# First block's two feed-forwards: the input norm's factor leaves the rounded rows and comes in at the gate and at the output

## The chip, the cores and the metric

The kernel runs on one core of a Trainium2 chip. The metric is the device time of one execution in microseconds (us); lower is better. Engines are named as the profile names them: PE is TensorE's matmul side (PEld its weight loads), DVE is VectorE, ACT is ScalarE, POOL is GpSimd, and SP is the engine whose queue issues the DMAs.

## The reference

The program is two transformer blocks in sequence over one batch of 512 tokens of width 1024, all in float32. The change touches only the two feed-forwards of the first block. Cut to them:

```python
def _rmsnorm(x, g):
    y = x * lax.rsqrt(jnp.mean(x * x, axis=-1, keepdims=True) + NORM_EPS)
    return y * g

def _swiglu(x, w_gate, w_up, w_down):
    return (jax.nn.silu(x @ w_gate) * (x @ w_up)) @ w_down

# first block (one layer), D_FF = 2816
f = _swiglu(_rmsnorm(x, ffn1_pre_g), ffn1_w_gate, ffn1_w_up, ffn1_w_down)
x = x + 0.5 * _rmsnorm(f, ffn1_post_g)
...                                        # attention branches, gates, w_out
x = x + _rmsnorm(merged @ w_out, mix_post_g)
f = _swiglu(_rmsnorm(x, ffn2_pre_g), ffn2_w_gate, ffn2_w_up, ffn2_w_down)
x = x + 0.5 * _rmsnorm(f, ffn2_post_g)
# second block (two layers) follows; its modulation vectors are silu(c) @ ada_w
```

The factor s = rsqrt(mean(x²) + eps) is one number per token. With G and U the two products of the rows x·g without it, the feed-forward is silu(s·G) · (s·U) @ w_down, which equals s · ((silu(s·G) · U) @ w_down).

## The kernel before

**Layout.** Everything is kept transposed: features on the 128 partitions, the 512 tokens along the free axis. x is 8 tiles `x[:, k, :]` of 128 x 512 (k = 0 to 7). Every float32 product is made of three matmuls in the rounded format: the operand is split into a high part (rounded copy) and a low part (the rest), and `pe_tile` (lines 242 to 244) multiplies high·high, high·low and low·high. For the rows of x the parts are `hh` (h_hi) and `hl` (h_lo), for weights `whi` and `wlo`.

**Weights.** All weights stream in chunks of 128 output features, 512 KB each: `sp_stream` issues the DMA into one of four `raw` slots, `act_hi` on ACT makes the high part (L217, four slots), `pool_stream` on POOL subtracts it to make the low part (L226, two slots, so the low part of chunk n waits until chunk n-2 is multiplied), then PE multiplies the chunk (24 matmuls). ACT has one queue in program order, in which `act_hi` of chunk n+2 stands between the other work of chunk n (`AHEAD = 2`).

**Feed-forward.** `FeedForward` has 11 passes of four chunks each for the up part: chunk 0 and 2 of a pass are gate columns, 1 and 3 the matching up columns, into banks 0 to 3. In ACT's queue a pass reads: `act_hi` of chunk 2, silu of bank 0 (L851), `act_hi` of chunk 3, rounding of the first hidden tile (`ahi0`, L854), and the same for the second half with the next pass's first two chunks. DVE multiplies silu with the up bank (`mul`, L870) and makes the low part of the hidden tile (`alo`, L872). The down part has 2 x 12 chunks; its results are copied from the banks to `f` (L880). The first two chunks of the first pass are multiplied together by `pe_two`: tile k of chunk 0 as soon as `hh[k]`, `hl[k]` are there, and tile k of chunk 1 three tiles later.

**The norm in front (`n1` before the first feed-forward, `n3` before the second).** ACT squares the 8 tiles (`rms_act`, L284); PE sums each over its partitions with a matrix of ones (`rms_pe`, L293, into bank 7); ACT takes the root (L286), DVE the reciprocal (L305), PE spreads the factor over the partitions into bank 6 (L299); `pre_dve` multiplies x, gain and factor (L326), ACT rounds to `hh` (L335), DVE subtracts to get `hl` (L329), and then `pe_two` begins. Before `n3` comes the norm `p2` of the mixer's output, whose `post_dve` writes t (L314) and the new x (L316), tile by tile.

**Also in these stretches.** `Modulation` (`ada`) computes the second block's modulation vectors on DVE during the feed-forward: four products of 128 x 1024 per pass (L789) with a DMA each, issued on SP's queue behind the fourth weight chunk of the pass; the DMA of product j waits for product j-2, so SP cannot issue the next pass's weights before DVE has done products 0 and 1.

Of the kernel before, what the change touches and what calls it, by code (L numbers as in the profile page):

```python
# [134 lines left out]
class Machine:  # L135
# [45 lines left out]
    def sp_stream(self, sp, s, arrays, layer=0, part=None, after=None, each=None):  # L181


        def one(i, j):
# [10 lines left out]
            if each is not None:  # L195
                each(j)
# [91 lines left out]
    def rms_pe(self, pe, nm, sq=None):  # L288
        m, sq = self.m, self.sq if sq is None else sq
        for k in range(KD):  # L290
            pe.wait_ge(*m.done(f"{nm}.sq{k}"))
            for t in range(NT):
                x = pe.matmul(self.bank[7][32 * t:32 * t + 32, 0:P], self.ones[:, 0:32], by_time(sq[:, k, :], t),  # L293
                              start=k == 0, stop=k == KD - 1)
            x.then_inc(*m.mark("pe", f"{nm}.sum{k}"))
# [13 lines left out]
    def post_dve(self, dve, nm, gain, half):  # L309
        m = self.m  # L310
        self.rms_dve(dve, nm)
        for k in range(KD):
            t = self.tmp[4 + k % 4]
            dve.scalar_tensor_tensor(t[:, :], self.f[:, k, :], gain(k), self.bank[6][:, :], ALU.mult, ALU.mult).then_inc(*m.mark("dve", f"{nm}.t{k}"))  # L314
            dve.wait_ge(*m.done(f"{nm}.t{k}"))
            dve.scalar_tensor_tensor(self.x[:, k, :], t[:, :], half, self.x[:, k, :], ALU.mult, ALU.add).then_inc(*m.mark("dve", f"{nm}.x{k}"))  # L316
        dve.wait_ge(*m.mine("dve"))


# [478 lines left out]
class FeedForward:  # L798


    def __init__(self, mc, nm, first, ready, ada=(None, None)):
        self.mc, self.nm, self.ready = mc, nm, ready
# [57 lines left out]
    def dve(self, dve):  # L860
        mc, m, nm = self.mc, self.mc.m, self.nm
        def up(i, j):
# [3 lines left out]
            if j % 2:  # L866
# [7 lines left out]
        def down(i, j):  # L874
# [1109 lines left out]
def build(nc, ins, out, known):  # L1984
    m = Counts(known)
    with ExitStack() as ctx:
# [50 lines left out]
        ff1 = FeedForward(mc, "ff1", 0, "n1.h", (ada[0], ada[1]))  # L2037
# [6 lines left out]
        ff2 = FeedForward(mc, "ff2", w_out.end, "n3.h", (ada[2], None))  # L2044
# [483 lines left out]
```

## Time and profile before

| | |
|---|---|
| runs | 2723.26, 2724.87, 2725.6 us (median 2724.87) |
| the profiled execution | 2723.53 us, span 2721.7 us |
| PE busy | 2604.1 us (96% of the span), mean granted clock 0.977 |
| DVE / ACT / POOL busy | 1005.1 / 1025.0 / 1059.7 us |
| chain that ended last | PE 90%, DVE 5%, ACT 2%, issue 1%, DMA 1% |

A profile shows one execution. "Busy" is the time in which an engine had an instruction in work; an engine that is busy 96% leaves some 118 us in which it waited, and the rows further down say where. The granted clock is TensorE's: 1.00 is 2.4 GHz, 0.50 is 1.2 GHz. A row of the timeline gives start, duration, engine, source line, operation and tiles, and in brackets how long the engine had been idle and what released it.

### The profile page before, as it was taken

How to read it: one execution, taken by the hardware profiler on the slowest of the kernel's cores; microseconds unless marked ns; L12 is line 12 of the kernel's file. 1: busy time of each engine (PE TensorE's matmuls, PEld its weight loads, DVE VectorE, ACT ScalarE, POOL GpSimd, SP SyncE). 2: the span in 40 equal slices, each digit the busy share in tenths (PEclk: the TensorE clock that was granted, in tenths of full speed). 3: DMA queues.
4: the chain of work that ended last, by engine and by line, in shares of the span. 5: the costliest groups of instructions: out<-in, count | busy, mean ns of one | idle time of the engine just before them, and what ended most of it. 6: DMA issues, size and time to landing. Idle time of an engine off the chain costs nothing.

```text
span 2721.7 us, 40331 instructions
## 1 busy us (share of the span) xinstructions
PE 2604.1 (96%) x16832; PEld 2105.3 (77%) x16832; DVE 1005.1 (37%) x1704; ACT 1025.0 (38%) x1594; POOL 1059.7 (39%) x570
## 2 busy tenths in 40 slices
PE   7999989999998999997999999999999999999999
PEld 5888867687886788885769678888877786788887
DVE  4444121304223544204474634432036555344310
ACT  4222222526233323224442644443245336444421
POOL 3444433343443344442333144444433323344443
PEclk9999989999998999998999899999999999999999
DMA  6555423120232555422220022232332100232222
GB/s 217 186 186 193 143 82 131 55 93 26 93 99 67 193 193 186 149 93 91 87 77 12 2 70 92 94 99 91 102 110 85 56 4 17 78 100 94 98 93 87
DMA packets 78308, 273.98 MB, mean 101 GB/s; under 512 B 8752, under 2 KB 9520, under 8 KB 78000
## 3 DMA queue, kind: packets, MB, share of 16 engines
q1 hardware_dynamic: 78128, 271.40, 30.0%
q8 instruction: 134, 2.20, 0.3%
q14 instruction: 46, 0.38, 0.1%
HBM read 269.27 MB, written 2.10 MB: 100 GB/s over the span
## 4 chain that ended last, share of the span: by engine, by line
PE 90%; DVE 5%; ACT 2%; issue 1%; DMA 1%; POOL 0%; SPq 0%; DVEq 0%; ACTq 0%; POOLq 0%
PE bank L242 24%; PE bank L244 24%; PE bank L243 24%; PE bank L1450 4%; PE bank L1701 3%; PE bank L722 1%; PE bank L724 1%; PE bank L723 1%; PE bank L1724 1%; PE bank L434 1%; PE bank L1303 1%; PE bank L635 1%; PE bank L637 1%; PE bank L636 1%; PE bank L421 1%
## 5 line engine op out<-in xcount | busy, mean ns | idle before, releaser
L226 POOL TENSOR_TENSOR w_lo<-raw,w_hi 128x1024 fp32r<-128x1024 f32 (+2 forms) x406 | 948.2, 2336 | 1382.7 <-PE bank L244 1103.0
L242 PE MATMUL bank<-h_hi,w_hi 128*128 128x512 f32 x2112 | 834.1, 395 | 25.9 <-DVE h_lo L349 12.6
L243 PE MATMUL bank<-h_lo,w_hi 128*128 128x512 f32 x2112 | 827.1, 392 | 0.0
L244 PE MATMUL bank<-h_hi,w_lo 128*128 128x512 f32 x2112 | 826.9, 392 | 0.0
L217 ACT ACTIVATE w_hi<-raw 128x1024 fp32r<-128x1024 f32 x408 | 426.3, 1052 | 458.8 <-PE bank L244 402.6
L242 PEld LDWEIGHTS bank<-h_hi,w_hi 128*128 128x128 f32 x2112 | 399.2, 189 | 130.1 <-issue 30.7
L244 PEld LDWEIGHTS bank<-h_hi,w_lo 128*128 128x128 f32 x2112 | 399.5, 189 | 84.2
L243 PEld LDWEIGHTS bank<-h_lo,w_hi 128*128 128x128 f32 x2112 | 400.2, 190 | 81.1 <-issue 0.5
L242 PE MATMUL bank<-hidden_hi,w_hi 128*128 128x512 f32 x704 | 278.1, 395 | 0.0
L244 PE MATMUL bank<-hidden_hi,w_lo 128*128 128x512 f32 x704 | 278.1, 395 | 0.0
L243 PE MATMUL bank<-hidden_lo,w_hi 128*128 128x512 f32 x704 | 278.1, 395 | 0.0
L952 DVE SCALAR_TENSOR_TENSOR tmp<-bank,layer_columns,tmp 128x511 f32<-128x511 f32 (+1 forms) x176 | 131.9, 750 | 219.1 <-ACT tmp L933 216.0
L244 PEld LDWEIGHTS bank<-hidden_hi,w_lo 128*128 128x128 f32 x704 | 131.9, 187 | 32.4
L242 PEld LDWEIGHTS bank<-hidden_hi,w_hi 128*128 128x128 f32 x704 | 131.9, 187 | 32.3
L243 PEld LDWEIGHTS bank<-hidden_lo,w_hi 128*128 128x128 f32 x704 | 131.9, 187 | 32.3
L789 DVE SCALAR_TENSOR_TENSOR ada<-ada,silu_c 128x1024 f32<-128x1024 f32 x96 | 127.1, 1355 | 14.5 <-DMA ada<-in_ada 10.7
L933 ACT ACTIVATE tmp<-bank,layer_columns 128x512 f32<-128x512 f32 x88 | 68.7, 781 | 160.2 <-PE bank L244 160.2
L870 DVE TENSOR_TENSOR tmp<-tmp,bank 128x512 f32<-128x512 f32 x44 | 30.3, 688 | 223.9 <-PE bank L244 223.9
L854 ACT ACTIVATE hidden_hi<-tmp 128x512 fp32r<-128x512 f32 x44 | 27.9, 634 | 198.7 <-DVE tmp L870 198.6
L966 DVE SCALAR_TENSOR_TENSOR x<-bank,mod,x 128x512 f32<-128x512 f32 x16 | 12.0, 751 | 225.4 <-PE bank L244 225.4
L880 DVE COPY f<-bank 128x512 f32<-128x512 f32 x16 | 11.1, 692 | 210.4 <-PE bank L244 210.4
L872 DVE TENSOR_TENSOR hidden_lo<-tmp,hidden_hi 128x512 fp32r<-128x512 f32 x44 | 70.4, 1600 | 30.9 <-ACT hidden_hi L854 30.9
(405 smaller groups left out, 2834.4 us busy)
## 6 DMA issues: line engine op xcount, KB each, us to landing
ada<-in_ada SPq DMA_DIRECT2D x96, 512.0 KB, 4.6
raw<-in_ff_up SPq DMA_DIRECT2D x88, 512.0 KB, 6.6
raw<-in_l.ff_up SPq DMA_DIRECT2D x88, 512.0 KB, 3.3
raw<-in_l_fm SPq DMA_DIRECT2D x36, 512.0 KB, 3.3
raw<-in_ff_down SPq DMA_DIRECT2D x32, 512.0 KB, 3.4
raw<-in_l.ff_down SPq DMA_DIRECT2D x32, 512.0 KB, 3.3
raw<-in_l_wo SPq DMA_DIRECT2D x16, 512.0 KB, 3.3
raw<-in_ff_down SPq DMA_DIRECT2D x16, 384.0 KB, 3.1
```

The costliest lines, as they stand in the source:

```text
L217: act.activation(self.whi[slot][:, :], self.raw[slot][:, :], ACT.Copy).then_inc(self.hi_made, 1)
L226: pool.tensor_tensor(self.wlo[lo][:, 0:kt * P], self.raw[slot][:, 0:kt * P], self.whi[slot][:, 0:kt * P].bitcast(F32), ALU.subtract).then_ ...
L242: pe.matmul(bank[:, :], wh[:, b], hi[:, k, :], start=first, stop=False)
L243: pe.matmul(bank[:, :], wh[:, b], lo[:, k, :], start=False, stop=False)
L244: return pe.matmul(bank[:, :], wl[:, b], hi[:, k, :], start=False, stop=last)
L789: dve.scalar_tensor_tensor(slot, slot, 1.0, mc.silu_c[:, :], ALU.mult, ALU.mult, accum_out=mc.ada_sum[:, j:j + 1]).then_inc(*m.mark("dve", ...
L870: dve.tensor_tensor(mc.tmp[2 + q][:, :], mc.tmp[q][:, :], mc.bank[j][:, :], ALU.mult).then_inc(*m.mark("dve", f"{nm}.mul{q}"))
L872: dve.tensor_tensor(mc.al[:, i * 2 + q, :], mc.tmp[2 + q][:, :], mc.ah[:, i * 2 + q, :].bitcast(F32), ALU.subtract).then_inc(*m.mark("dve" ...
L933: act.activation(mc.tmp[j][:, :], mc.bank[j][:, :], ACT.Identity, scale=self.column("tap2", i * 4 + j), bias=self.column("conv_b", i * 4 + ...
L952: dve.scalar_tensor_tensor(t[:, back:T], mc.bank[j][:, 0:T - back], self.column(f"tap{2 - back}", i * 4 + j), t[:, back:T], ALU.mult, ALU. ...
L1450: x = pe.matmul(bank(k, i)[a, c * CH:c * CH + CH], left(a, c), right(a, c), start=True, stop=True)
L1701: mm = lambda out, a, b, start=True, stop=True: pe.matmul(out, a, b, start=start, stop=stop)
```

## The change

For `n1` and `n3`:

- `bare_act` rounds x·gain to `hh` straight from x (no factor) and squares each tile right after, into a buffer of its own (`first_squares`); `bare_lo` on DVE makes `hl` from x, gain and `hh` in one operation. At `n3` `post_dve` does `bare_lo` of tile k-1 behind the new x of tile k.
- The sums of the squares stand inside `pe_two`, one tile's four matmuls in each step from the fourth on. The root (`bare_std_act`) follows in ACT's queue at the head of `ff.act`, ahead of `act_hi` of chunk 2. The spreading (`spread_pe`) stands in PE's queue behind chunk 2, and `bare_factor_dve` then copies the factor to SBUF (`factor`).
- A gate bank is multiplied by the factor on DVE (`half`), and silu reads that result instead of the bank. The down part's copies to `f` become products with the factor.
- SP's order at the start: x tiles 0-1, matrices, weights 0, x 2-3, weights 1, x 4-7, weights 2, c, weights 3. Before it was all of x, c, then the weights. ACT rounds weights 0 and 1 between the squares.

```diff
@@ pe_two
             if k < KD:
                 ...
                 ins = self.pe_tile(pe, s, 0, k, banks[0], hi, lo, k == 0, k == KD - 1)
                 if k == KD - 1:
                     ins.then_inc(self.chunk_done, 1)
+            if sums is not None and k >= lag:
+                self.square_sum_pe(pe, sums, self.first_squares, k - lag)
             if k >= lag:
@@ post_dve(self, dve, nm, gain, half, h=None, h_gain=None)
+        for k in range(KD + 1):
+            if k < KD:
+                t = self.tmp[4 + k % 4]
+                dve.scalar_tensor_tensor(t[:, :], self.f[:, k, :], gain(k), self.bank[6][:, :], ALU.mult, ALU.mult).then_inc(*m.mark("dve", f"{nm}.t{k}"))
+                dve.wait_ge(*m.done(f"{nm}.t{k}"))
+                dve.scalar_tensor_tensor(self.x[:, k, :], t[:, :], half, self.x[:, k, :], ALU.mult, ALU.add).then_inc(*m.mark("dve", f"{nm}.x{k}"))
+            if h is not None and k:
+                self.bare_lo(dve, h, h_gain, k - 1)
+    def bare_lo(self, dve, nm, gain, k):
+        dve.wait_ge(*self.m.done(f"{nm}.hh{k}"))
+        dve.scalar_tensor_tensor(self.hl[:, k, :], self.x[:, k, :], gain(k), self.hh[:, k, :].bitcast(F32), ALU.mult, ALU.subtract).then_inc(*self.m.mark("dve", f"{nm}.h{k}"))
+    def bare_act(self, act, nm, ready, gain, landed=None, weights=None):
         for k in range(KD):
+            if ready is not None:
+                act.wait_ge(*m.done(ready(k)))
+            if landed is not None and k % 2 == 0:
+                act.wait_ge(landed[k // 2], 16)
+            act.activation(self.hh[:, k, :], self.x[:, k, :], ACT.Copy, scale=gain(k)).then_inc(*m.mark("act", f"{nm}.hh{k}"))
+            act.activation(self.first_squares[:, k, :], self.x[:, k, :], ACT.Square).then_inc(*m.mark("act", f"{nm}.sq{k}"))
+            if weights is not None and k % 2 and k // 2 < AHEAD:
+                self.act_hi(act, weights, 0, k // 2)
+    def bare_std_act(self, act, nm):
+        act.wait_ge(*m.done(f"{nm}.sum{KD - 1}"))
+        act.activation(self.tmp[2][:, 0:P], self.bank[7][:, 0:P], ACT.Sqrt, bias=self.eps, scale=1.0 / D).then_inc(*m.mark("act", f"{nm}.std"))
+    def bare_factor_dve(self, dve, nm):
+        self.rms_dve(dve, nm)
+        dve.tensor_copy(self.factor[:, :], self.bank[6][:, :]).then_inc(*self.m.mark("dve", f"{nm}.factor"))
+        dve.wait_ge(*self.m.done(f"{nm}.factor"))
@@ FeedForward.pe
             mc.pe_chunk(pe, self.up, i, j, mc.bank[j], mc.hh, mc.hl)
+            if i == 0 and j == 2:
+                mc.spread_pe(pe, self.norm)
@@ FeedForward.act
+        mc.bare_std_act(act, self.norm)
         def up(i, j):
             q = j // 2
             mc.act_hi(act, self.up, i, j + AHEAD)
             if j % 2 == 0:
-                mc.chunk_ready(act, self.up, i, j)
-                act.wait_ge(*m.done(f"{nm}.mul{q}", back=1))
-                act.activation(mc.tmp[q][:, :], mc.bank[j][:, :], ACT.Silu).then_inc(*m.mark("act", f"{nm}.silu{q}"))
+                act.wait_ge(*m.done(f"{nm}.half{q}"))
+                act.activation(mc.tmp[q][:, :], mc.tmp[q][:, :], ACT.Silu).then_inc(*m.mark("act", f"{nm}.silu{q}"))
@@ FeedForward.dve
+        mc.bare_factor_dve(dve, self.norm)
         def up(i, j):
             q = j // 2
             if self.ada_up:
                 self.ada_up.dve(dve, i, j)
-            if j % 2:
+            if j % 2 == 0:
+                mc.chunk_ready(dve, self.up, i, j)
+                dve.wait_ge(*m.done(f"{nm}.mul{q}", back=1))
+                dve.tensor_tensor(mc.tmp[q][:, :], mc.bank[j][:, :], mc.factor[:, :], ALU.mult).then_inc(*m.mark("dve", f"{nm}.half{q}"))
+            else:
@@ down
-                dve.tensor_copy(mc.f[:, i * 4 + o, :], mc.bank[o][:, :]).then_inc(*m.mark("dve", f"{nm}.f{o}"))
+                dve.tensor_tensor(mc.f[:, i * 4 + o, :], mc.bank[o][:, :], mc.factor[:, :], ALU.mult).then_inc(*m.mark("dve", f"{nm}.f{o}"))
@@ act_first, pe_first
-            mc.rms_act(act, "n1", mc.x, None, landed=mc.x_landed)
-            for j in range(AHEAD):
-                mc.act_hi(act, ff1.up, 0, j)
-            mc.pre_act(act, "n1")
+            mc.bare_act(act, "n1", None, lambda k: col("ffn1_pre_g", k), mc.x_landed, ff1.up)
-            mc.rms_pe(pe, "n1")
-            mc.rms_pe(pe, "n3")
```

How the instructions stand in the queues, at three places. First ACT, at the start of the program, from the last rounding of x to the second rounding of a hidden tile; `w_hi_58` is the high part of chunk 2 of the first pass, `w_hi_59` that of chunk 3. Before:

```order
L335 ACTIVATE h_hi<-tmp_69 128x512 [waits dve_done]
L2173 ACT_TABLE_LOAD
L2173 ACTIVATE silu_c<-silu_c 128x1024 [waits c_landed]
L217 ACTIVATE w_hi_58<-raw_54 128x1024 [waits chunk_multiplied,weights_landed2]
L851 ACTIVATE tmp_62<-bank 128x512 [waits pe_done,chunk_multiplied]
L217 ACTIVATE w_hi_59<-raw_55 128x1024 [waits chunk_multiplied,weights_landed3]
L854 ACTIVATE hidden_hi<-tmp_64 128x512 [waits dve_done]
```

and in the changed kernel:

```order
L2228 ACT_TABLE_LOAD
L2228 ACTIVATE silu_c<-silu_c 128x1024 [waits c_landed]
L354 ACT_TABLE_LOAD
L354 ACTIVATE tmp_64<-bank,columns 128x128 [waits pe_done]
L217 ACTIVATE w_hi_58<-raw_54 128x1024 [waits chunk_multiplied,weights_landed2]
L895 ACT_TABLE_LOAD
L895 ACTIVATE tmp_62<-tmp_62 128x512 [waits dve_done]
L217 ACTIVATE w_hi_59<-raw_55 128x1024 [waits chunk_multiplied,weights_landed3]
L898 ACTIVATE hidden_hi<-tmp_64 128x512 [waits dve_done]
```

The root (L354), which waits for PE's last sum, now stands ahead of the high part of chunk 2; and the silu ahead of the high part of chunk 3 no longer waits for a multiplied chunk but for DVE. The second feed-forward has the same order, without the row of `silu_c` and the load ahead of L354.

Second PE, in the changed kernel, from the end of `pe_two` to the beginning of chunk 3; 21 matmuls of chunk 2 are left out:

```order
L301 MATMUL bank<-first_squares,matrices 32x128 [waits act_done]
L301 MATMUL bank<-first_squares,matrices 32x128 x3
L242 MATMUL bank<-h_hi,w_hi_57 128x512
L243 MATMUL bank<-h_lo,w_hi_57 128x512
L244 MATMUL bank<-h_hi,w_lo_61 128x512
L242 MATMUL bank<-h_hi,w_hi_58 128x512 [waits weight_lo_made,pe_done]
...
L244 MATMUL bank<-h_hi,w_lo_60 128x512
L310 MATMUL bank<-tmp_65,matrices 128x128 [waits dve_done]
L310 MATMUL bank<-tmp_65,matrices 128x128 x3
L242 MATMUL bank<-h_hi,w_hi_59 128x512 [waits weight_lo_made,pe_done]
```

Before, the rows L293 and L299 (there the same operations) all stood ahead of the first matmul of chunk 0; now the last sum is three matmuls ahead of the end of chunk 1, and the spreading is behind the whole of chunk 2.

Third DVE, in the changed kernel, at the head of the second feed-forward (behind the new x of the last tile):

```order
L329 SCALAR_TENSOR_TENSOR x<-tmp_69,x 128x512 [waits dve_done]
L336 SCALAR_TENSOR_TENSOR h_lo<-x,columns,h_hi 128x512 [waits act_done] x2
L316 RECIPROCAL tmp_65<-tmp_64 128x128 [waits act_done,dve_done]
L359 COPY forget_sum<-bank 128x512 [waits pe_done]
L831 SCALAR_TENSOR_TENSOR ada_81,ada_sum<-ada_81,silu_c 128x1024 [waits ada_landed0,dve_done]
L914 TENSOR_TENSOR tmp_62<-bank,forget_sum 128x512 [waits pe_done,chunk_multiplied]
L831 SCALAR_TENSOR_TENSOR ada_82,ada_sum<-ada_82,silu_c 128x1024 [waits ada_landed1]
L919 TENSOR_TENSOR tmp_64<-tmp_62,bank 128x512 [waits pe_done,act_done,chunk_multiplied]
```

The copy of the factor (L359, waits for the spreading on PE) and one modulation product (L831) stand ahead of the first gate product (L914), which silu waits for.

## Rows read from the trace of the kernel before

**Rows 1.** The page: the chain that ended last, by engine.
```profile
PE 90%; DVE 5%; ACT 2%; issue 1%; DMA 1%; POOL 0%; SPq 0%; DVEq 0%; ACTq 0%; POOLq 0%
```

**Rows 2.** Timeline of PE, first norm to the second pass of the first feed-forward.
```profile
19.57 0.76 PE L242 MATMUL bank<-h_hi,w_hi 128*128 128x512 f32 x1 [3.56 <-DVE h_lo L329]
...
33.21 0.39 PE L244 MATMUL bank<-h_hi,w_lo 128*128 128x512 f32 x1
33.57 0.47 PE L242 MATMUL bank<-h_hi,w_hi 128*128 128x512 f32 x1
...
44.35 0.39 PE L244 MATMUL bank<-h_hi,w_lo 128*128 128x512 f32 x1
46.61 0.47 PE L242 MATMUL bank<-h_hi,w_hi 128*128 128x512 f32 x1 [1.87 <-POOL w_lo L226]
```

**Rows 3.** Stretches of PE: length, busy (instructions), granted clock, DMA share, GB/s.
```profile
34.00:44.00 10.00, 10.00 (x46) 1.00 0.67 229
886.00:889.00 3.00, 3.00 (x8) 0.51 0.00 0
1559.50:1565.00 5.50, 5.45 (x36) 0.50 0.01 3
1423.20:1426.00 2.80, 2.80 (x24) 1.00 0.57 187
```

**Rows 4.** Timeline of PE around the second feed-forward's norm (p2, then n3).
```profile
862.12 1.96 PE L293 MATMUL bank<-h_squares,matrices 128*32 128x128 f32 x64
865.55 1.16 PE L299 MATMUL bank<-tmp,matrices 128*128 128x128 f32 x8 [1.48 <-DVE tmp L305]
...
898.59 0.39 PE L244 MATMUL bank<-h_hi,w_lo 128*128 128x512 f32 x1
...
911.84 0.47 PE L242 MATMUL bank<-h_hi,w_hi 128*128 128x512 f32 x1 [1.72 <-POOL w_lo L226]
```

**Rows 5.** Timeline of ACT, at the start and where chunks 2 and 3 are prepared.
```profile
5.16 1.28 ACT L283 ACT_TABLE_LOAD   x1 [5.16 <-DMA x<-in_x]
6.57 2.41 ACT L284 ACTIVATE h_squares<-x 128x512 f32<-128x512 f32 x4
12.44 0.37 ACT L286 ACTIVATE tmp<-bank,columns 128x128 f32<-128x128 f32 x1 [0.78 <-PE bank L293]
13.07 1.06 ACT L217 ACTIVATE w_hi<-raw 128x1024 fp32r<-128x1024 f32 x1 [0.27 <-DMA raw<-in_ff_up]
42.96 1.06 ACT L217 ACTIVATE w_hi<-raw 128x1024 fp32r<-128x1024 f32 x1 [3.83 <-DMA raw<-in_ff_up]
893.56 1.28 ACT L851 ACT_TABLE_LOAD   x1
896.30 0.60 ACT L851 ACTIVATE tmp<-bank 128x512 f32<-128x512 f32 x1 [1.45 <-PE bank L244]
```

**Rows 6.** Timeline of POOL, DVE and SP's queue in the first feed-forward's first pass.
```profile
31.02 2.40 POOL L226 TENSOR_TENSOR w_lo<-raw,w_hi 128x1024 fp32r<-128x1024 f32 x1 [12.14 <-PE bank L244]
39.77 1.22 DVE L789 SCALAR_TENSOR_TENSOR ada<-ada,silu_c 128x1024 f32<-128x1024 f32 x1
38.26 2.00 SPq L192 DMA_DIRECT2D raw<-in_ff_up  x4
```

**Rows 7.** Groups of DVE instructions: count, busy us, mean ns, idle before.
```profile
L872 DVE TENSOR_TENSOR hidden_lo<-tmp,hidden_hi 128x512 fp32r<-128x512 f32 x44 | 70.4, 1600 | 30.9 <-ACT hidden_hi L854 30.9
L870 DVE TENSOR_TENSOR tmp<-tmp,bank 128x512 f32<-128x512 f32 x44 | 30.3, 688 | 223.9 <-PE bank L244 223.9
```

**Rows 8.** Timeline of DVE, p2's products, tile after tile.
```profile
866.74 0.75 DVE L314 SCALAR_TENSOR_TENSOR tmp<-f,columns,bank 128x512 f32<-128x512 f32 x1 [1.25 <-PE bank L299]
868.13 0.74 DVE L314 SCALAR_TENSOR_TENSOR tmp<-f,columns,bank 128x512 f32<-128x512 f32 x1
```

**Rows 9.** Timeline of PE, two waits of other stages.
```profile
1423.15 0.39 PE L722 MATMUL bank<-w_hi,h_hi 128*128 128x256 f32 x1 [2.56 <-POOL w_lo L226]
1559.55 1.94 PE L1724 MATMUL bank<-matrices,rows 128*128 128x128 f32 x8 [3.07 <-ACT probs L1785]
```

More of the change, by code:

```diff
@@ L194, in one @@
                 after(i)
-            if each is not None:
+            if each is not None and i == 0:
                 each(j)
@@ L255, in pe_chunk, with pe_two @@
         ins.then_inc(self.chunk_done, 1)
-    def pe_two(self, pe, s, banks, hi, lo, layer, tiles, lag=3):
+    def pe_two(self, pe, s, banks, hi, lo, layer, tiles, lag=3, sums=None):
         for k in range(KD + lag):
@@ L290, in rms_pe, with square_sum_pe, spread_pe @@
         for k in range(KD):
[L291 to L295, printed above, removed]
+            self.square_sum_pe(pe, nm, sq, k)
+        self.spread_pe(pe, nm)
+    def square_sum_pe(self, pe, nm, sq, k):
+        m = self.m
+        pe.wait_ge(*m.done(f"{nm}.sq{k}"))
+        for t in range(NT):
+            x = pe.matmul(self.bank[7][32 * t:32 * t + 32, 0:P], self.ones[:, 0:32], by_time(sq[:, k, :], t),
+                          start=k == 0, stop=k == KD - 1)
+        x.then_inc(*m.mark("pe", f"{nm}.sum{k}"))
+    def spread_pe(self, pe, nm):
+        m = self.m
         pe.wait_ge(*m.done(f"{nm}.rows"))
@@ L306, in rms_dve, with post_dve @@
         dve.wait_ge(*m.done(f"{nm}.rstd"))
-    def post_dve(self, dve, nm, gain, half):
+    def post_dve(self, dve, nm, gain, half, h=None, h_gain=None):
         m = self.m
         self.rms_dve(dve, nm)
-        for k in range(KD):
[L313 to L317, printed above, removed]
+        for k in range(KD + 1):
[6 more added lines that the diff above has]
+                self.bare_lo(dve, h, h_gain, k - 1)
+        dve.wait_ge(*m.mine("dve"))
@@ L798, with __init__ @@
 class FeedForward:
-    def __init__(self, mc, nm, first, ready, ada=(None, None)):
-        self.mc, self.nm, self.ready = mc, nm, ready
+    def __init__(self, mc, nm, first, ready, ada=(None, None), norm=None):
+        self.mc, self.nm, self.ready, self.norm = mc, nm, ready, norm
         self.ada_up, self.ada_down = ada
@@ L809, in __init__, with sp @@
         self.end = self.down.end
-    def sp(self, sp, arrays):
+    def sp(self, sp, arrays, begin=None):
         ada = lambda a: a and (lambda i: a.sp(sp, i))
-        self.mc.sp_stream(sp, self.up, arrays, after=ada(self.ada_up))
+        self.mc.sp_stream(sp, self.up, arrays, after=ada(self.ada_up), each=begin)
         self.mc.sp_stream(sp, self.down, arrays, after=ada(self.ada_down))
@@ L823, in up @@
         def up(i, j):
-            pe.wait_ge(*m.done(f"{nm}.{'mul' if j % 2 else 'silu'}{j // 2}", back=1))
+            pe.wait_ge(*m.done(f"{nm}.{'mul' if j % 2 else 'half'}{j // 2}", back=1))
             if i == 0 and j < 2:
                 if j == 0:
-                    mc.pe_two(pe, self.up, mc.bank, mc.hh, mc.hl, 0, tiles)
+                    mc.pe_two(pe, self.up, mc.bank, mc.hh, mc.hl, 0, tiles, sums=self.norm)
                 return
             mc.pe_chunk(pe, self.up, i, j, mc.bank[j], mc.hh, mc.hl)
+            if i == 0 and j == 2:
+                mc.spread_pe(pe, self.norm)
         mc.run(pe, self.up, up)
@@ L2016, in build @@
         mc.ah = at("hidden_hi", [P, KF, T], F32R, 0)
+        mc.first_squares = at("first_squares", [P, KD, T], F32, 30)
+        mc.factor = second.F if second is not None else mc.sbuf("factor", [P, T])
         mc.al = at("hidden_lo", [P, KF, T], F32R, KF)
@@ L2043, in build @@
         w_out = Stream("wo", gates.end, 1, [("w_out", 8, j, KD) for j in range(8)])
-        ff2 = FeedForward(mc, "ff2", w_out.end, "n3.h", (ada[2], None))
+        ff2 = FeedForward(mc, "ff2", w_out.end, "n3.h", (ada[2], None), "n3")
         turn_by = lambda j: "dve" if j % 2 else "act"
@@ L2201, in dve_first @@
         def dve_first(dve):
-            mc.pre_dve(dve, "n1", lambda k: col("ffn1_pre_g", k))
+            for k in range(KD):
+                mc.bare_lo(dve, "n1", lambda k: col("ffn1_pre_g", k), k)
             dve.wait_ge(*m.done("ada.c"))
```

31 lines of the change are left out of this document (19 added, 12 removed).

## The prediction, on record before the changed kernel ran

> **What bounds the kernel now.** I read the chain that ended last first: PE has 90% of it [rows 1]. A change that adds no matmuls and removes none can only move PE's waits and PE's clock. So I read PE's timeline at the two places that it touches. At the start the first product of the feed-forward begins at 19.57, the last one of `pe_two` starts at 33.21, chunk 2 at 33.57, the last of chunk 3 at 44.35, and the second pass at 46.61, after 1.87 us for the low part of its weights [rows 2]. Chunks 2 and 3 are 47 steps in 10.78 us, 0.229 us a matmul, 5.5 us a chunk. `pe_two` takes (33.21 + 0.23) - 19.57 = 13.9 us for the same 48 matmuls: 2.9 us more, which is about 13 matmuls at twice the spacing, as in the stretch 886 to 889 with 8 matmuls at clock 0.51 [rows 3]. At the second place p2's factor is spread at 865.55, `pe_two` ends at 898.59 + 0.23 = 898.8, and the second pass begins at 911.84 after 1.72 us of wait [rows 4]. From the end of `pe_two` to the second pass it is 13.2 us in one (46.61 - 33.44) and 13.0 in the other.
>
> **The change part by part.** I cost each feed-forward as the time of the end of `pe_two`, and then from there to the second pass.
>
> *End of `pe_two`, first.* x's first part is there at 5.16; the seventh transfer of 512 KB, now weights 0, lets ACT go at 13.07 [rows 5]: 1.3 us each. In the new order weights 0 is the third (7.8) and the last of x the seventh (13.0). ACT: table load to 6.44, four operations of 0.60 to about 8.9, high part of chunk 0 to 10.0; POOL needs 2.40 [rows 6], so the low part is there at 12.5. DVE starts only when all of x has landed: `bare_lo` 0 from 13.05 to 13.75, PE from 13.9. The high part of chunk 1 stands behind four more operations and ends at 13.4; POOL subtracts from about 13.8 to 16.2. `bare_lo` has two inputs in SBUF, like the low part of the hidden tile L872, whose mean is 1.60 us where the gate product, with one input in PSUM, takes 0.69 [rows 7]. I let `bare_lo` 1 wait for POOL's end (ready 16.9) and the other six follow at 0.7 (21.1). PE, at the half clock until about 21.4 (4.5 us after its steady work begins), has then done 12 or 13 of 48 matmuls; 35.5 x 0.229 + 8 sums x 0.24 (1.96 us for eight at full clock [rows 4]) = 10.1 us more: 31.5 instead of 33.4. **-1.9** (bounds -4.5 and -0.5).
>
> The Trainium skill, page "SBUF — State Buffer", section "Who interferes with whom", says that a DVE instruction with two SBUF inputs and a GpSimd instruction that reads SBUF exclude each other for a whole instruction. By it `bare_lo` 1 waits 2.4 us, as I took; by the mean row it would wait 0.9 and this term would be about -3.4. The trace agrees that there is a block; how long one lasts no row here shows by itself.
>
> *End of `pe_two`, second.* Before, n3 is: x of eight tiles, sums, root, spreading, products. Now `bare_lo` joins post_dve's loop. A tile's t and x take 1.39 us (866.74 to 868.13 [rows 8]); with 0.69 more it is 2.07, and POOL is idle there. `h` 0 is ready at 870.2, `h` 6 at 882.6, `h` 7 at 883.4. PE gets 6 matmuls and a sum per tile: at the half clock 3.2 us, so a backlog forms; with the full clock from about 881 (1.62 us a tile, then 0.93 for the three last steps) it ends at 889.3. **-9.5** (bounds -11 and -8).
>
> *The wait ahead of chunk 2, twice.* The last sum stands one tile (0.69 us) ahead of `pe_two`'s end. From it: 0.2 us, root 0.37 (12.44 [rows 5]), high part of chunk 2 1.06 and POOL's 2.40 with 0.15 between. That is 4.2 us; less the tile 3.5; less 0.13 that stood there before: **+3.4**. Before, this high part was made under `pe_two` and only POOL's waited.
>
> *The clock after it, twice.* PE sat idle 2.56 us at 1423.15 and 3.07 us at 1559.55 [rows 9]; after the first the granted clock reads 1.00, after the second 0.50 [rows 3]. A wait of 3.5 us is nearest to the second. The half clock cost 2.9 us at the start, and in 886 to 889 about 1.5. I take **+1.7** (bounds 0 and 2.7).
>
> *The wait ahead of chunk 3, twice.* PE spreads the factor at the end of chunk 2: 1.19 us (865.55 to 866.74 [rows 4, 8]). DVE: factor copy 0.75, modulation product 0 1.15 (it takes 1.22 with its tail [rows 6]), gate product 0.69. ACT: silu 0.60 (896.30), and only now the high part of chunk 3, 1.06. POOL 2.40, then 0.2 of handovers: 8.1 us, nothing of it under matmuls but the spreading itself. **+8.1** (bounds 7.3, if each hands over before its recorded end, and 10.5, if the product waits for its DMA or for POOL).
>
> *The clock after it, twice.* 6.9 us of real idleness: the half clock is sure. **+2.1** (bounds 1.3 and 2.7).
>
> *The wait ahead of the second pass, twice.* Now 1.9 and 1.7 us: SP issues those weights at 38.26, behind modulation product 1, and they land at 42.96. In the new order product 1 is done 5.0 us behind the end of chunk 2, the weights land at about 10.2, the low part is ready at 13.9, and chunk 3 ends at 15.7. So nothing is left of it: **-1.8**.
>
> *At nothing:* the gate product's 0.69 in 20 later half passes (DVE is 37% busy, the bank is needed three chunks later, 16 us; without that cover 14 us); the factor in the copies to `f` (PSUM and SBUF in, 0.69 as L870); the new load of the root's table.
>
> *Sum.* -1.9 - 9.5 + 2 x (3.4 + 1.7 + 8.1 + 2.1 - 1.8) = -11.4 + 27.0 = +15.6 us. The profiled execution took 2723.53, so 2739.1; the median of the runs is 1.3 higher, so **2740.5**.
>
> **The rivals.**
>
> *The clock holds through the 3.5 us wait.* For it: 2.56 us did no harm. Against: 3.07 us did. 2 x 1.7 less: 2737.1.
>
> *The root's table load lies in the open.* In the first feed-forward a load now stands ahead of the root. At 893.56 a load ran, and its silu only at 896.30, after a wait for PE [rows 5]: a load does not wait with its instruction. If it did, 1.28 more: 2741.8. The Trainium skill, page "ScalarE: Activation LUTs", section "What ACT_TABLE_LOAD costs", gives about 2.66 us for a switch with its drain; by that it would be 2743.2. The rows show 1.28 for the load and nothing of a drain.
>
> *Faster, the other side.* If the high part of chunk 3 were not held behind silu, the two stalls ahead of it would go, 2 x (8.1 + 2.1 - 1.8 of a wait that then returns): 2740.5 - 16.8 = 2723.7; with the clock kept as well and the early bound of the first `pe_two` about 2717.7. It decides as soon as less than about 3 us of the 8.1 remain. Against it speaks the order in ACT's queue, in which silu stands ahead of that operation; for it only that I have put the chain together from pieces and never seen it whole.
>
> *The weights come late in every pass.* Modulation product 1 now stands behind the gate product, so behind a multiplied chunk: 0.7 + 1.2, up to 2.4 for POOL, then SP's DMA, 4.7 us of landing, 1.06 and 2.40: some 12.5 us at best and 15 at worst, against 16.5 for three chunks. If landings took 2 us longer, each of 20 passes would lose about 0.5 to 1: 2750 to 2760.
>
> *It acts on nothing that counts*: 2725. Both stretches are in the open on PE, so hardly.
>
> **How the numbers follow.** My sum as it stands 0.68, with its own bounds 2736 to 2745; clock held 0.13; table load open 0.05; late weights 0.06; other side 0.05, of which half within 0.2%; nothing 0.03. A measurement of this kernel tells about 0.2% (5.4 us) from no change: below 2719.4 is faster, above 2730.3 slower. So slower 0.91, same 0.06, faster 0.03. The range 2733 to 2747 takes in the held clock and the open load, and the bounds of the first terms where they fall together.
>
> **What would show it.** In the changed kernel's trace: PE's first L242 at about 13.9 and chunk 2 at about 35 after an idle time of 3.5 us put down to POOL `w_lo`; then the spreading, and some 7 us idle to chunk 3, with DVE's factor copy, one modulation product, one gate product, silu, L217 and L226 in a row under it; the same a second time behind n3; granted clock 0.50 behind each. No wait ahead of the second pass. Wrong would be the prediction if L217 of chunk 3 ran before silu, if PE waited in later passes, or if the clock fell for longer than one chunk.

## The result, and the profile after

| | before | changed kernel |
|---|---|---|
| median of the runs | 2724.07 us (2722.38 to 2725.6, 4 runs) | 2743.39 us (2743.2 to 2744.32, 4 runs) |
| ratio to before | | 1.0074, interval 1.0062 to 1.0086 |
| span of the profiled execution | 2721.7 us | 2742.5 us |
| PE busy, mean granted clock | 2604.1 us, 0.977 | 2612.6 us, 0.973 |
| DVE / ACT / POOL busy | 1005.1 / 1025.0 / 1059.7 us | 1093.3 / 1028.9 / 1058.7 us |

The changed kernel is 19.3 us slower, inside the range on record (2733 to 2747); 15.6 were predicted.

DVE's busy time grew by 88 us, of which the 96 modulation products make 66.6 (a mean of 2.02 us each, before 1.36). Its share of the chain that ended last did not grow (4%, before 5%); why the products became longer was not tested.

The page of the changed kernel, its chain by engine. It answers to [rows 1]: PE still has 90% of it, and "issue" 2% where it had 1%.

```profile
PE 90%; DVE 4%; ACT 2%; issue 2%; POOL 1%; DMA 0%; SPq 0%; DVEq 0%; POOLq 0%; ACTq 0%
```

PE's timeline in the changed kernel, first feed-forward, answers to [rows 2]:

```profile
31.33 0.42 PE L301 MATMUL bank<-first_squares,matrices 128*32 128x128 f32 x8
32.58 0.43 PE L301 MATMUL bank<-first_squares,matrices 128*32 128x128 f32 x8
...
36.94 0.47 PE L242 MATMUL bank<-h_hi,w_hi 128*128 128x512 f32 x1 [3.05 <-POOL w_lo L226]
...
44.07 1.05 PE L310 MATMUL bank<-tmp,matrices 128*128 128x128 f32 x8
51.90 0.77 PE L242 MATMUL bank<-h_hi,w_hi 128*128 128x512 f32 x1 [6.78 <-POOL w_lo L226]
```

Read it in three lengths. The last matmul of `pe_two` starts at 33.49 and ends its 0.23 at 33.72; before it was 33.44. Chunk 2 begins at 36.94, after 3.05 us of idle time, and the spreading at its end is at 44.07: 7.13 us for a chunk that takes 5.5. Chunk 3 begins 7.83 us behind that, and the second pass begins at 60.27, 8.37 us later and with no wait. Before, the second pass began at 46.61 [rows 2]. The first feed-forward has lost 13.7 us up to there.

The same place in the second feed-forward answers to [rows 4]:

```profile
879.69 1.16 PE L310 MATMUL bank<-tmp,matrices 128*128 128x128 f32 x8 [1.48 <-DVE tmp L316]
884.55 0.76 PE L242 MATMUL bank<-h_hi,w_hi 128*128 128x512 f32 x1 [3.70 <-DVE h_lo L336]
...
904.62 0.43 PE L301 MATMUL bank<-first_squares,matrices 128*32 128x128 f32 x8
909.00 0.76 PE L242 MATMUL bank<-h_hi,w_hi 128*128 128x512 f32 x1 [3.05 <-POOL w_lo L226]
917.23 1.05 PE L310 MATMUL bank<-tmp,matrices 128*128 128x128 f32 x8
925.06 0.76 PE L242 MATMUL bank<-h_hi,w_hi 128*128 128x512 f32 x1 [6.79 <-POOL w_lo L226]
```

From p2's spreading to the end of `pe_two` (905.77) it is 26.1 us where it was 33.3, but the second pass begins at 932.23, 52.5 us after the spreading where it was 46.3: a gain of 7.2 becomes a loss of 6.2. The losses of the two places make 19.9 of the 20.8 us between the spans.

What stood under the longer wait is on three engines. DVE and then POOL, first feed-forward:

```profile
45.16 0.69 DVE L359 COPY forget_sum<-bank 128x512 f32<-128x512 f32 x1 [10.67 <-PE bank L310]
45.88 1.22 DVE L831 SCALAR_TENSOR_TENSOR ada<-ada,silu_c 128x1024 f32<-128x1024 f32 x1
...
47.03 0.69 DVE L914 TENSOR_TENSOR tmp<-bank,forget_sum 128x512 f32<-128x512 f32 x1
```

```profile
34.46 2.34 POOL L226 TENSOR_TENSOR w_lo<-raw,w_hi 128x1024 fp32r<-128x1024 f32 x1 [18.93 <-ACT w_hi L217]
49.41 2.34 POOL L226 TENSOR_TENSOR w_lo<-raw,w_hi 128x1024 fp32r<-128x1024 f32 x1 [12.61 <-ACT w_hi L217]
```

And ACT:

```profile
33.07 0.37 ACT L354 ACTIVATE tmp<-bank,columns 128x128 f32<-128x128 f32 x1 [11.76 <-PE bank L301]
33.33 1.05 ACT L217 ACTIVATE w_hi<-raw 128x1024 fp32r<-128x1024 f32 x1
34.40 1.28 ACT L895 ACT_TABLE_LOAD   x1
47.75 0.63 ACT L895 ACTIVATE tmp<-tmp 128x512 f32<-128x512 f32 x1 [12.07 <-DVE tmp L914]
48.29 1.04 ACT L217 ACTIVATE w_hi<-raw 128x1024 fp32r<-128x1024 f32 x1
```

ACT had nothing to do for 11.76 us ahead of the root and for 12.07 us ahead of silu, with a weight's rounding (L217) next in its queue both times. POOL begins each low part as soon as that rounding is there, and PE begins each chunk when POOL is done.

The granted clock behind the waits (stretches of PE: length, busy (instructions), granted clock, DMA share, GB/s):

```profile
37.00:44.00 7.00, 7.00 (x24) 0.76 0.00 0
52.00:60.00 8.00, 8.00 (x23) 0.63 0.97 396
909.00:917.00 8.00, 8.00 (x24) 0.65 0.00 0
925.00:932.00 7.00, 6.94 (x24) 0.76 1.02 405
```

PE is busy all through and does 23 or 24 matmuls in 7 or 8 us, which before took 5.5: in all four chunks the clock is at its lower level for a part of the time.

### The profile page after: what moved, and what is told of

It is laid out like the page before. It is cut to its first block, busy times and chain, and to the rows that moved or that the text cites. A ratio compares the mean times of both kernels' runs of the same rounds, so it can differ in the third digit from the quotient of the medians.

```text
span 2742.5 us, 40358 instructions
## 1 busy us (share of the span) xinstructions
PE 2612.6 (95%) x16832; PEld 2110.1 (77%) x16832; DVE 1093.3 (40%) x1734; ACT 1028.9 (38%) x1594; POOL 1058.7 (39%) x570
## 4 chain that ended last, share of the span: by engine, by line
PE 90%; DVE 4%; ACT 2%; issue 2%; POOL 1%; DMA 0%; SPq 0%; DVEq 0%; POOLq 0%; ACTq 0%
PE bank L242 24%; PE bank L243 24%; PE bank L244 24%; PE bank L1499 4%; PE bank L1750 3%; PE bank L764 1%; PE bank L1773 1%; PE bank L765 1%; PE bank L766 1%; PE bank L476 1%; PE bank L1352 1%; PE bank L677 1%; PE bank L679 1%; PE bank L678 1%; PE bank L451 1%
## 5 line engine op out<-in xcount | busy, mean ns | idle before, releaser
L242 PE MATMUL bank<-h_hi,w_hi 128*128 128x512 f32 x2112 | 840.2, 398 | 56.7 <-DVE h_lo L336 21.1
L217 ACT ACTIVATE w_hi<-raw 128x1024 fp32r<-128x1024 f32 x408 | 426.2, 1052 | 497.5 <-PE bank L244 404.2
L831 DVE SCALAR_TENSOR_TENSOR ada<-ada,silu_c 128x1024 f32<-128x1024 f32 x96 | 193.7, 2019 | 4.7 <-DMA ada<-in_ada 4.5
L242 PEld LDWEIGHTS bank<-hidden_hi,w_hi 128*128 128x128 f32 x704 | 132.0, 187 | 32.2
L929 DVE TENSOR_TENSOR f<-bank,forget_sum 128x512 f32<-128x512 f32 x16 | 11.1, 692 | 210.6 <-PE bank L244 210.6
L895 ACT ACTIVATE tmp<-tmp 128x512 f32<-128x512 f32 x44 | 27.8, 632 | 135.9 <-DVE tmp L914 135.9
```

What stands on the lines that cost most here:

```text
L217: act.activation(self.whi[slot][:, :], self.raw[slot][:, :], ACT.Copy).then_inc(self.hi_made, 1)
L242: pe.matmul(bank[:, :], wh[:, b], hi[:, k, :], start=first, stop=False)
L831: dve.scalar_tensor_tensor(slot, slot, 1.0, mc.silu_c[:, :], ALU.mult, ALU.mult, accum_out=mc.ada_sum[:, j:j + 1]).then_inc(*m.mark("dve", ...
```

## The experiments

Each is compared with the kernel before, in the same job. The first four build on each other, from the changed kernel; the fifth and sixth start from the fourth; the seventh and eighth from the changed kernel. Where two kernels of different jobs are set side by side by their medians, the difference carries what lies between the jobs: the kernel before had 2724.07 us in the job of the result, 2722.48 in that of the first four experiments, 2721.90 in that of the fifth to eighth, and 2722.18 in that of the ninth. The intervals of the ratios do not have this; small steps below are therefore read in the traces as well. A profile is of one execution and not of the median one.

**First: the high part of chunk 2 ahead of the root, in ACT's queue.**

```diff
@@ FeedForward.act
+        mc.act_hi(act, self.up, 0, 2)
         mc.bare_std_act(act, self.norm)
         def up(i, j):
             q = j // 2
-            mc.act_hi(act, self.up, i, j + AHEAD)
+            if i or j:
+                mc.act_hi(act, self.up, i, j + AHEAD)
```

> The changed kernel with one move in ACT's queue: the high part of chunk 2 of each first pass is made ahead of the root. Theory (ACT's order makes both waits): the wait of 3.05 us ahead of chunk 2 and the half clock behind it (chunk 2 took 7.1 us instead of 5.5) go in both feed-forwards, 2 x (3.1 + 1.65) = 9.5 us less than the changed kernel's 2743.4: 2734. Rival (POOL's two slots or the weights' DMA hold chunk 2): no change, 2743.

Measured: 2732.17 us, ratio to before 1.0036 (1.0022 to 1.0051), 11.2 us less than the changed kernel. PE's timeline of this kernel:

```profile
39.59 1.05 PE L310 MATMUL bank<-tmp,matrices 128*128 128x128 f32 x8
47.41 0.76 PE L242 MATMUL bank<-h_hi,w_hi 128*128 128x512 f32 x1 [6.78 <-POOL w_lo L226]
```

Chunk 2 has no wait ahead of it (it begins at 34.12 and ends after 5.5 us), and the wait ahead of chunk 3 is what it was. One operation's place in ACT's queue was worth two waits of 3.05 us and the clock behind them: from the changed kernel's trace 3.1 + 1.65 and 3.1 + 2.75, 10.6 us. (Taken each against the kernel before of its own job, the two kernels are 9.6 us apart.)

**Second: chunk 3's high part ahead of the root too.**

```diff
@@ FeedForward.act
         mc.act_hi(act, self.up, 0, 2)
+        mc.act_hi(act, self.up, 0, 3)
         mc.bare_std_act(act, self.norm)
...
-            if i or j:
+            if i or j > 1:
```

> As the last, and the high part of chunk 3 is made ahead of the root too, so that it no longer waits for silu. Theory: the wait of 6.8 us ahead of chunk 3 goes, but the next thing that is late is the second pass's weights, which SP may issue only behind modulation product 1, some 5 us after chunk 2: they land at about +10, are ready at +13.7, and chunk 3 ends at +6.7. So a wait of 6 to 7 us takes its place ahead of the second pass and the time stays at 2732 to 2735. Rival (the wait ahead of chunk 3 is all there is to gain): 2 x (6.8 + 2.9) = 19 us less than with chunk 2 alone, about 2716.

Measured: 2733.53 us, 1.0042 (1.0027 to 1.0057); against the first experiment nothing was won. PE in this kernel:

```profile
39.18 1.05 PE L310 MATMUL bank<-tmp,matrices 128*128 128x128 f32 x8
53.35 0.77 PE L242 MATMUL bank<-h_hi,w_hi 128*128 128x512 f32 x1 [7.64 <-POOL w_lo L226]
```

The wait has moved to the second pass. ACT's timeline of the same kernel says why:

```profile
49.71 1.06 ACT L217 ACTIVATE w_hi<-raw 128x1024 fp32r<-128x1024 f32 x1 [4.47 <-DMA raw<-in_ff_up]
```

The weights of the second pass themselves are late: SP issues them behind modulation products 0 and 1, and DVE does those behind the copy of the factor. My prediction had called the wait ahead of the second pass gone; it was only hidden under the one ahead of chunk 3.

**Third: modulation products 0 and 1 ahead of the factor in DVE's queue.**

```diff
@@ FeedForward.dve
+        m.turn(self.up.name, 0)
+        for j in range(2):
+            self.ada_up.dve(dve, 0, j)
+        m.turn("", 0)
         mc.bare_factor_dve(dve, self.norm)
...
-            if self.ada_up:
+            if self.ada_up and (i or j > 1):
```

> As the last, and DVE does modulation products 0 and 1 of the first pass ahead of the factor, in its idle time while it waits for the root. Theory: SP is free early and the weights of the second pass are there; what remains ahead of the second pass is ACT's chain (gate product, silu, up product, rounding, high part, low part), 8.4 us after chunk 2 against 6.7: a wait of 1.7, as long as before the change. Total 2718 to 2721, faster than the kernel before by 0.1 to 0.2%. If the products were not what held SP: as the last kernel.

Measured: 2719.72 us, 0.9992 (0.9982 to 1.0001): 13.8 us less than the second, and within 0.2% of before. One wait is left in each feed-forward:

```profile
48.54 0.47 PE L242 MATMUL bank<-h_hi,w_hi 128*128 128x512 f32 x1 [2.31 <-POOL w_lo L226]
...
909.89 0.47 PE L242 MATMUL bank<-h_hi,w_hi 128*128 128x512 f32 x1 [2.31 <-POOL w_lo L226]
```

The clock behind the two, though, is not the same:

```profile
49.00:52.00 3.00, 3.00 (x9) 0.50 0.46 175
910.50:913.50 3.00, 3.00 (x15) 1.00 0.52 175
```

**Fourth: the second pass's first high part ahead of the first silu.**

```diff
@@ FeedForward.act
         mc.bare_std_act(act, self.norm)
+        mc.act_hi(act, self.up, 0, 4)
...
-            if i or j > 1:
+            if i or j > 2:
```

> As the last, and the high part of the second pass's first chunk stands ahead of the first silu. Theory: the last wait of 1.7 us (1.9 before the change) ahead of the second pass goes as well, in both feed-forwards: 3 to 4 us less than the last kernel, 2715 to 2717. Rival (POOL or the landing limits it): no change.

Measured: 2711.96 us, 0.9965 (0.9952 to 0.9978), 7.8 us less than the third. I had expected half of that. The two waits of 2.31 are gone (4.6 us), and so is the half clock behind the first of them, which I had not counted: ten matmuls of the third kernel took from 48.54 to 52.49, 3.95 us, where they take 2.4 at the full clock, so about 1.6 us. Another 1.2 us lie ahead of the waits (the spreading of the first feed-forward at 38.50, in the third kernel at 39.70), in PE's slow first products, which the fifth experiment comes to; the edit does not touch them. The third's profiled execution took 2723.18 us, 3.5 more than its median, and whether its median execution had that half clock is not shown. From here on PE runs without a wait from the first product to the second pass of the first feed-forward.

**Fifth: DVE's wait for all of x taken away.** Each `bare_lo` waits for its own `hh` anyway, which is made from a tile that has landed.

```diff
@@ DVE at the start
-            for q in range(4):
-                dve.wait_ge(mc.x_landed[q], 16)
             dve.wait_ge(mc.const_landed, 32)
```

> The last kernel (chunks 2, 3 and 4 rounded early, products early: 2712), and DVE no longer waits for all of x at the start of the program: each subtraction waits for its tile's high part alone. Theory (the 2.3 us that the first product came later than forecast, 16.2 instead of 13.9, are DVE's first subtraction, held by its wait for all of x and then by POOL's subtraction of chunk 1): PE begins at 12.4 to 12.7 instead of 16.0, and the kernel is 3 to 4 us faster, 2708 to 2709. Rival (a DVE free early holds POOL's subtractions off instead): PE begins later than 13.5 and the gain is under 2 us.

Measured: 2709.34 us, 0.9953 (0.9938 to 0.9967), 2.6 us less than the fourth.

```profile
12.30 0.76 PE L242 MATMUL bank<-h_hi,w_hi 128*128 128x512 f32 x1 [12.30 <-POOL w_lo L226]
...
35.70 1.05 PE L310 MATMUL bank<-tmp,matrices 128*128 128x128 f32 x8
```

PE begins 3.7 us earlier than in the fourth (16.02), but the spreading comes only 2.8 us earlier (35.70 against 38.50): PE's first products stood 0.43 us apart instead of 0.23 until 17.1 here and until 18.7 there, so for 4.8 us from the beginning and not 2.7. Twice the spacing looks like the half clock, and I call it so, but the profile's granted clock does not show it at this place. In the changed kernel, too, nine matmuls begin in 4 us and the clock reads 1.00:

```profile
16.00:20.00 4.00, 3.77 (x9) 1.00 0.02 6
```

Nor does the longer slow stretch belong to the earlier beginning for certain: in the changed kernel it lasted 4.0 us (16.23 to 20.2), in the first experiment, whose PE queue is the same up to there, about 6.0 (15.81 to 21.8). By the medians, each against the kernel before of its own job, the fifth gains 2.0 us.

**Sixth: the sums in one piece behind the two chunks.**

```diff
@@ pe_two
-            if sums is not None and k >= lag:
-                self.square_sum_pe(pe, sums, self.first_squares, k - lag)
@@ FeedForward.pe
-                    mc.pe_two(pe, self.up, mc.bank, mc.hh, mc.hl, 0, tiles, sums=self.norm)
+                    mc.pe_two(pe, self.up, mc.bank, mc.hh, mc.hl, 0, tiles)
+                    for k in range(KD):
+                        mc.square_sum_pe(pe, self.norm, mc.first_squares, k)
```

> The 2712 kernel with the sums of the squares in one piece behind the first two chunks, not one in each step among their tiles. Theory (a sum among the tiles costs 0.56 us of PE's time and one in a piece 0.24): 8 x 0.3 = 2.5 us less in each feed-forward; in the second some of it was in the wait for the tiles. 3 to 5 us faster, 2707 to 2709. Rival (the steps are bound by something else): no change, 2712.

Measured: 2708.85 us, 0.9953 (0.9938 to 0.9968), 3.1 us less than the fourth. PE in this kernel:

```profile
29.62 1.95 PE L299 MATMUL bank<-first_squares,matrices 128*32 128x128 f32 x64
...
31.51 0.50 PE L242 MATMUL bank<-h_hi,w_hi 128*128 128x512 f32 x1
```

In one piece the eight sums take (31.51 - 29.62) / 8 = 0.24 us each. Among the tiles one takes 0.56: in the changed kernel a sum and a tile repeat every 32.58 - 31.33 = 1.25 us, and a tile alone is 0.69. Eight times 0.32 is 2.6 us a feed-forward. The traces of the fourth and the sixth show all of it in the second (from p2's spreading to its own 32.2 us, now 29.5) but 1.4 in the first (spreading at 38.50, now 37.08): PE began 0.2 later there, and its slow first products lasted until 21.1 instead of 18.7. In the second feed-forward a wait of 0.85 us ahead of the second pass is new:

```profile
903.97 0.47 PE L242 MATMUL bank<-h_hi,w_hi 128*128 128x512 f32 x1 [0.85 <-POOL w_lo L226]
```

1.4 + 2.7 - 0.85 is 3.3 us, beside the 3.1 of the medians.

**Seventh: matmuls in the waits of the changed kernel.** 13 products of 128 x 512 into a bank whose content nobody uses stand ahead of chunk 2, and 28 behind the spreading. They add work and take none away.

```diff
@@ FeedForward.pe
                     mc.pe_two(pe, self.up, mc.bank, mc.hh, mc.hl, 0, tiles, sums=self.norm)
+                    for _ in range(13):
+                        pe.matmul(mc.bank[5][:, :], mc.hh[:, 0, 0:P], mc.hh[:, 0, :], start=True, stop=True)
...
                 mc.spread_pe(pe, self.norm)
+                for _ in range(28):
+                    pe.matmul(mc.bank[5][:, :], mc.hh[:, 0, 0:P], mc.hh[:, 0, :], start=True, stop=True)
```

> The changed kernel (2743) with matmuls into an unused bank in the two waits of each feed-forward: 13 behind the first two chunks, 28 behind the spreading (they compute nothing that is used). Theory (the half clock behind the waits costs 1.65 us in chunk 2 and 2.9 us in chunk 3): the waits stay as they are and the chunks behind them run at full clock, 2 x 4.55 = 9 us faster, 2734 to 2736. Rival (the slow matmuls come from the late operands and not from the clock): 2743 or later.

Measured: 2737.17 us, 1.0055 (1.004 to 1.007): 6.2 us less than the changed kernel, where I expected 9. (Each against the kernel before of its own job it is 4.1 us less; the spans of the two profiles are 7.4 apart.) PE's timeline and the stretches of chunks 2 and 3 in both feed-forwards:

```profile
34.13 3.12 PE L872 MATMUL bank<-h_hi 128*128 128x512 f32 x13
...
42.94 1.05 PE L310 MATMUL bank<-tmp,matrices 128*128 128x128 f32 x8
43.75 6.63 PE L878 MATMUL bank<-h_hi 128*128 128x512 f32 x28
50.82 0.47 PE L242 MATMUL bank<-h_hi,w_hi 128*128 128x512 f32 x1 [0.45 <-POOL w_lo L226]
...
57.51 0.47 PE L242 MATMUL bank<-h_hi,w_hi 128*128 128x512 f32 x1 [0.97 <-POOL w_lo L226]
```

```profile
37.50:42.50 5.00, 5.00 (x23) 1.00 0.00 0
51.00:56.00 5.00, 5.00 (x23) 1.00 1.00 395
906.00:911.00 5.00, 5.00 (x23) 1.00 0.00 0
919.50:924.50 5.00, 5.00 (x23) 1.00 1.00 392
```

With PE kept busy the clock is 1.00 in all four, chunk 2 takes 5.54 us instead of 7.13, and chunk 3 begins 7.88 us behind the spreading as it did without (7.83). So the idle time of PE is what costs the clock, and the waits' own length does not depend on it. The half clock is not paid in full, however: without it chunk 3 ends before the second pass's weights are ready, and a wait of 0.97 us appears ahead of that pass. Of the 2.8 us that are missing to my 9 by the medians, that wait and 0.25 us of it in the second feed-forward are 1.2; chunk 2 begins 0.5 later in the first (37.40 against 36.94), and `pe_two` of the second ends 0.7 later behind its spreading (26.8 us against 26.1).

**Eighth: the change at the second feed-forward alone.** The first keeps its norm, its order of transfers, silu from the bank and copies to `f` as before.

```diff
@@ FeedForward.pe, .act, .dve (self.norm is empty for the first)
-            if i == 0 and j == 2:
+            if self.norm and i == 0 and j == 2:
...
-        mc.bare_std_act(act, self.norm)
+        if self.norm:
+            mc.bare_std_act(act, self.norm)
```

> The change in the second feed-forward alone; the first with its norm, silu and order of DMAs as before the change. Theory (the traces give +13.7 us for the first and +6.3 us for the second, and they add up): 2724 + 6 = 2729 to 2732. Rival (the second one gains by itself, and what it seems to lose is handed on from the first): at or under 2724.

Measured: 2728.46 us, 1.0026 (1.0015 to 1.0036), 6.6 us more than before in the same job. The waits of 3.05 and 6.77 us stand at 893.89 and 909.88. From p2's spreading (864.70) to the second pass (916.96) its trace has 52.3 us, 6.0 more than before; in the changed kernel it was 6.2 more. The second place so costs the same whether or not the first is changed, and the two add. In this trace the first feed-forward is not quite that of before: it has a wait of 0.94 us ahead of chunk 2 and none ahead of the second pass, and p2's spreading comes 0.85 us earlier.

**Ninth: the fifth and the sixth together,** on the kernel of the fourth.

> The kernel of the fourth experiment (2711.96) with both single edits of the fifth and sixth: DVE does not wait for all of x, and the sums stand in one piece behind the two chunks. Apart they gave 2709.34 (-2.6) and 2708.85 (-3.1). Theory: the first moves PE's beginning, the second takes time out of the steps of both feed-forwards, so the two add, as far as PE is the one that sets the steps: 2706 to 2707. Rival: once PE begins earlier, the steps are set by the rows' arrival and not by PE, so that cheaper sums give nothing in the first feed-forward: 2708 to 2709. The trace should show PE's first product at about 12.4 and the end of pe_two at about 29 to 31.

Measured: 2705.86 us (2704.51 to 2707.82, 5 runs), 0.9943 (0.9929 to 0.9957). PE in the first feed-forward:

```profile
12.39 0.77 PE L242 MATMUL bank<-h_hi,w_hi 128*128 128x512 f32 x1 [12.39 <-POOL w_lo L226]
...
25.23 1.95 PE L299 MATMUL bank<-first_squares,matrices 128*32 128x128 f32 x64
...
32.69 1.05 PE L308 MATMUL bank<-tmp,matrices 128*128 128x128 f32 x8
```

The two add (2711.96 - 2.6 - 3.1 = 2706.3): with cheaper sums PE still finds its rows ready. The trace has `pe_two` over at 25.15 and the sums behind it at 27.1, not at 29 to 31 as I expected. That expectation was mis-sized: in the fifth `pe_two` ended at 30.25 with 4.5 us of sums in it, and without them that is 25.8. This is the fastest of all kernels here: 16.3 us less than before, 37.5 less than the changed kernel, by the medians (35.6 if each is taken against the kernel before of its own job). It keeps the whole change, and differs from the changed kernel only in the order of operations in ACT's, DVE's and PE's queues and in one wait less. No run makes the same moves in the kernel before, which also waits 1.87 and 1.72 us for the weights of its second passes [rows 2, 4]; how much of the 16.3 us is owed to the change itself is not shown.

## Why the prediction was right, and by how much its terms were off

| term, us | predicted, each | first, measured | second, measured |
|---|---|---|---|
| end of `pe_two` | -1.9 / -9.5 | +0.3 | -7.2 |
| wait ahead of chunk 2 | +3.4 | +3.1 | +3.1 |
| clock after it | +1.7 | +1.65 | +2.75 |
| wait ahead of chunk 3, with the spreading | +8.1 | +7.8 | +7.8 |
| clock after it | +2.1 | +2.9 | +1.7 |
| wait ahead of the second pass | -1.8 | -2.0 | -2.0 |
| sum | 11.6 / 4.0 | 13.7 | 6.2 |

**The mechanism was right.** Two waits per feed-forward, put down to POOL's `w_lo`, with root and silu ahead of the weights' rounding in ACT's queue: the first experiment takes one pair away by moving that rounding, the seventh shows the clock to be their consequence, the eighth that the two places add.

**The term that was mis-sized is the end of `pe_two`,** by 2.2 us in the first and 2.3 in the second: 4.5, where the sum missed by 4.3 (19.9 against 15.6) and the other terms nearly cancel. Both measured values lie outside the bounds that I had given the term (-4.5 to -0.5, and -11 to -8); that the total stayed in its range is owed to the size of the other terms. One step of the term failed and cost this, a second failed and cost nothing.

- "8 sums x 0.24": a sum among the tiles takes 0.56. Eight times 0.32 is 2.6 us a feed-forward, in both somewhat more than the difference; the sixth experiment shows that the place of the sums is the cause. With it falls the sentence that my working starts from, that a change which adds and removes no matmuls can only move PE's waits and its clock: here the same matmuls became dearer by where they stood. The price was taken from a row in which 64 of these matmuls stand together [rows 4], and did not hold for eight of them between others.
- "PE from 13.9": PE began at 16.23. I had let POOL's block fall on `bare_lo` 1; it fell on `bare_lo` 0. DVE's group in the first 22 us of the changed kernel, and POOL beside it:

```profile
L336 DVE SCALAR_TENSOR_TENSOR h_lo<-x,columns,h_hi x8: 739/739/2612, 13.5 to 20.0; 128x512 fp32r<-128x512 f32 x8
```

```profile
13.18 2.35 POOL L226 TENSOR_TENSOR w_lo<-raw,w_hi 128x1024 fp32r<-128x1024 f32 x1 [0.86 <-ACT w_hi L217]
```

The median of the eight is 0.74 us, one takes 2.61. POOL had begun at 13.18, 0.29 us ahead of DVE, and DVE's first operation ended at 16.08, 0.55 us after POOL's end at 15.53. The Trainium skill, page "SBUF — State Buffer", section "Who interferes with whom", says that the one that comes first has the shared ports for its whole instruction and the other is held; the trace agrees, with 2.61 us against 0.74 for the same form. That the block was whole was right, but which tile it hit was a matter of 0.3 us. PE so began 2.3 us later than I had it, but this didn't reach the end of `pe_two`: I had 12 or 13 matmuls done at 21.4, after a half clock of 4.5 us (a figure that no row gives) and a wait for `bare_lo` 1. In the changed kernel PE ran from 16.23 without a wait, the slow spacing ended at 20.2 (the granted clock reads 1.00, see the fifth experiment), and 12 matmuls were done at 21.07, as this row of PE's timeline shows, in which the first sum follows the fourth tile of chunk 0.:

```profile
21.07 0.43 PE L301 MATMUL bank<-first_squares,matrices 128*32 128x128 f32 x8
```

Two errors cancelled here: PE began later, and its slow stretch was shorter and had no wait in it. That was luck.

**The clock terms** came out 0.7 us short in each feed-forward (4.5 against 3.8), and single ones were off by up to 1.05. **The waits** were 0.3 us shorter each than the chain of pieces.

**The rivals.** The clock did not hold through the first wait (0.76 in 37 to 44). The loads did not lie in the open: the one for silu ran at 34.40, 13 us ahead of its instruction, and the root began 0.49 us after the last sum's beginning. The Trainium skill, page "ScalarE: Activation LUTs", section "What ACT_TABLE_LOAD costs", gives about 2.66 us for a switch, load and drain together; here a load is 1.28, and where one stands in the open no drain shows: it began at 17.66, 0.02 us behind the end of the operation ahead of it, and its silu at 18.95. No later pass waited for weights. The other side needed chunk 3's rounding to be free of silu; when I freed it in the second experiment, the late weights took its place and nothing was won. So even its price was wrong as it stood: -16.8 needs the modulation products moved as well, which is the third experiment.

About 0.9 us between the spans is not in the table. One place is in the second block: PE's wait of 2.56 us at 1423.15 in the kernel before left the clock at 1.00 [rows 3, 9]; the same wait of the changed kernel is followed by

```profile
1443.60:1446.40 2.80, 2.80 (x14) 0.52 0.50 187
```

Nothing of the change reaches there; I did not try what decides it.

## What to carry to other kernels

When a value is made later, look in each engine's queue for what stands behind its first reader and is needed sooner: here the places of three weight roundings and two modulation products in their queues were worth 31.4 us (2743.39 to 2711.96; 29.8 if each is taken against the kernel before of its own job), more than the change cost. Move such operations ahead, one at a time, and look where the wait goes; it may only uncover the next one, as the late weights in the second experiment. Price small matmuls by a row in which they stand as they will stand.

## What the runs showed of the hardware that I had not expected

- The eight matmul records of a sum (128 x 128, weights of 32 columns) took 0.24 us in a row of 64 and 0.56 us alone between tiles of 128 x 512.
- An idle time of 2.31 us on PE was followed by the half clock (0.50) in one feed-forward and by the full clock (1.00) in the other of the same execution; one of 2.56 us by the full clock in the kernel before (1.00) and by the half clock in the changed one (0.52). All of 3.05 us and more that I looked at in these feed-forwards were followed by the half clock.
- PE's first products stood 0.43 us apart, twice the usual spacing, while the profile's granted clock read 1.00. This lasted 2.7 us in the fourth experiment, 4.0 in the changed kernel, 4.8 in the fifth and the sixth, and about 6.0 in the first, so that beginning 3.7 us earlier gave 2.8. What sets its length is open.
